# GpSimd multiplies the latent and query tiles by their row scale, in place of VectorE

**Profiler page.** How to read it: one execution, slowest core, us unless ns; L and a number is a source line. 1 busy time by engine, 2 the same in 40 slices (tenths; PEclk the granted TensorE clock), 3 DMA queues, 4 the chain that set the end, 5 groups by cost and what they waited for, 6 DMA issues and landing times.

```text
span 1887.2 us, 33469 instructions
## 1 busy us (share of the span) xinstructions
PE 1770.7 (94%) x12372; PEld 1597.1 (85%) x12372; DVE 914.5 (48%) x2245; ACT 736.9 (39%) x1457; POOL 949.7 (50%) x724
## 2 busy tenths in 40 slices
PE   6996899999999989999899899999989999999988
PEld 6995799988999989989666466656989999999988
DVE  5897799844224255662444444443162222222293
ACT  5555444453544444532132333332252222222332
POOL 4993799966998865644110000001545455555542
PEclk9997999999999999999898999998999999999999
DMA  7321445443445431223002155555312222222201
GB/s 206 101 83 48 132 160 177 158 147 112 157 139 174 157 112 46 89 60 120 1 0 76 44 158 155 163 157 162 125 45 90 90 89 89 75 81 69 88 23 51
DMA packets 183289, 198.55 MB, mean 105 GB/s; under 512 B 32985, under 2 KB 138035, under 8 KB 183170
## 3 DMA queue, kind: packets, MB, share of 16 engines
q1 hardware_dynamic: 178414, 191.92, 32.7%
q10 hardware_dynamic: 4756, 5.04, 0.8%
HBM read 192.14 MB, written 4.79 MB: 104 GB/s over the span
## 4 chain that ended last, share of the span: by engine, by line
PE 77%; DVE 10%; POOL 7%; ACT 3%; issue 3%; DMA 1%; SPq 0%; ACTq 0%; DVEq 0%; POOLq 0%
PE bank L2313 19%; PE bank L2315 19%; PE bank L2314 19%; POOL WL L1339 4%; PE bank L2905 4%; PE bank L2939 3%; PE bank L2863 3%; PE bank L2804 1%; DVE AL L1575 1%; POOL WL L1337 1%; DVE bank L1603 1%; PE bank L2785 1%; DVE AL L1571 1%; DVE X L1613 1%; ACT WH L665 1%
## 5 line engine op out<-in xcount | busy, mean ns | idle before, releaser
L1339 POOL TENSOR_TENSOR WL<-RAW,WH 128x1024 fp32r<-128x1024 f32 (+2 forms) x281 | 593.0, 2118 | 281.1 <-ACT WH L665 279.7
L2313 PE MATMUL bank<-AH,WH 128*128 128x288 f32 x2112 | 640.6, 303 | 43.9 <-DVE AL L1575 16.7
L2314 PE MATMUL bank<-AL,WH 128*128 128x288 f32 x2112 | 630.3, 298 | 0.0
L2315 PE MATMUL bank<-AH,WL 128*128 128x288 f32 x2112 | 629.8, 298 | 0.0
L2313 PEld LDWEIGHTS bank<-AH,WH 128*128 128x128 f32 x2112 | 404.3, 191 | 56.3 <-DVE AL L1575 20.5
L2314 PEld LDWEIGHTS bank<-AL,WH 128*128 128x128 f32 x2112 | 404.8, 192 | 0.7
L2315 PEld LDWEIGHTS bank<-AH,WL 128*128 128x128 f32 x2112 | 404.2, 191 | 0.0
L665 ACT ACTIVATE WH<-RAW 128x1024 fp32r<-128x1024 f32 (+1 forms) x283 | 293.4, 1045 | 278.1 <-PE bank L2315 272.8
L2313 PE MATMUL bank<-BH,WH 128*128 128x288 f32 (+1 forms) x1120 | 338.0, 302 | 13.8 <-DVE S L1624 4.1
L2314 PE MATMUL bank<-BL,WH 128*128 128x288 f32 (+1 forms) x1120 | 334.2, 298 | 0.0
L2315 PE MATMUL bank<-BH,WL 128*128 128x288 f32 (+1 forms) x1120 | 334.2, 298 | 0.0
(11 more groups left out here) (273 smaller groups left out, 2073.0 us busy)
## 6 DMA issues: line engine op xcount, KB each, us to landing
RAW<-in_w_up SPq DMA_DIRECT2D x48, 1024.0 KB, 5.4
RAW<-in_w_down SPq DMA_DIRECT2D x48, 1024.0 KB, 5.0
RAW<-in_cache_kv_latent SPq DMA_DIRECT2D x128, 256.0 KB, 2.8
RAW<-in_conv_pw SPq DMA_DIRECT2D x16, 512.0 KB, 6.8
RAW<-in_conv_pw SPq DMA_DIRECT2D x8, 1024.0 KB, 4.9
RAW<-in_ple_gate SPq DMA_DIRECT2D x8, 1024.0 KB, 5.0
RAW<-in_cache_k_rope SPq DMA_DIRECT2D x128, 32.0 KB, 2.8
RAW<-in_w_o SPq DMA_DIRECT2D x4, 1024.0 KB, 4.9
```

What stands on the lines that cost most here:

```text
L1339: nc.gpsimd.tensor_tensor(dst, src, hi, ALU.subtract).then_inc(lo_done, 1)
L2313: nc.tensor.matmul(out, wh, xh, start=first, stop=False)
L2314: nc.tensor.matmul(out, wh, xl, start=False, stop=False)
L2315: return nc.tensor.matmul(out, wl, xh, start=False, stop=last)
```

**Timings so far.**

- time, median of 3 executions: 1884.16 us
- lowest and highest: 1883.97 and 1888.96 us
- the profiled execution: own time: 1888.96 us
- the profiled execution: span of the trace: 1887.2 us
- TensorE busy, share of the span: 94%
- VectorE, ScalarE, GpSimd busy: 48%, 39%, 50%
- chain that ended last: TensorE, VectorE, GpSimd, ScalarE: 77%, 10%, 7%, 3%
- mean granted TensorE clock: 0.97

**Reference program.**

```python
import jax, jax.numpy as jnp

def rms_norm(x, g):
    xf = x.astype(jnp.float32)
    y = xf * lax.rsqrt(jnp.mean(xf * xf, axis=-1, keepdims=True) + EPS)
    return (y * g.astype(jnp.float32)).astype(x.dtype)
...
def shared_kv(x, pos, kv_in_g, w_dkv, kv_norm_g):
    h = rms_norm(x, kv_in_g)
    ckr = h @ w_dkv
    c_kv = rms_norm(ckr[..., :KV_LORA], kv_norm_g)
    k_rope = rope(ckr[..., KV_LORA:], pos)
    return c_kv, k_rope

def mla_query(h, pos, w_dq, q_norm_g, w_uq, w_uk):
    B, T = h.shape[:2]
    cq = rms_norm(h @ w_dq, q_norm_g)
    q = (cq @ w_uq).reshape(B, T, N_HEADS, QK_NOPE + QK_ROPE)
    q_rope = rope(q[..., QK_NOPE:], pos)
    q_lat = jnp.einsum('bthn,chn->bthc', q[..., :QK_NOPE], w_uk)
    return q_lat, q_rope
...
def run_group(x, ple, pos, conv_prev, past_c, past_kr, W):
    for i in range(DEPTH):                      # DEPTH 2: layer 0 convolution, layer 1 attention
        h = rms_norm(x, W['norm_mix_pre'][i])
        if i < N_A:
            m, st = conformer_conv(h, ...)
        else:
            if j == 0:
                c_kv, k_rope = shared_kv(x, pos, W['kv_in_norm'], W['w_dkv'], W['kv_norm'])
            q_lat, q_rope = mla_query(h, pos, W['w_dq'][j], W['q_norm'][j], W['w_uq'][j], W['w_uk'])
            ...                                 # attention over the prompt, or over the cached pages
            m = mla_output(o_lat, W['w_uv'], W['w_o'][j])
        x = x + rms_norm(m, W['norm_mix_post'][i])
        h = rms_norm(x, W['norm_ff_pre'][i])
        x = x + rms_norm(sq_relu_mlp(h, W['w_up'][i], W['w_down'][i]), W['norm_ff_post'][i])
        x = x + jax.nn.sigmoid(x @ W['ple_gate'][i]) * (ple[i] @ W['ple_proj'][i])
```

**Patch.** The product of a tile and its row scale moves from VectorE to a new function `scale` on GpSimd, which writes one of two buffers `scaled` in SBUF; the row scale of `ck` and `cq` is now kept in SBUF (R2) and no longer in a PSUM bank. VectorE multiplies the `ck` tiles by the gain in a second operation. For `cq` the gain goes into the split: ScalarE applies it as its scale, VectorE in a multiply-and-subtract that reads `scaled` and AH. A buffer is written again when the split, or the gain for `ck`, of two tiles before has been done. On GpSimd's list the 8 `ck` tiles stand among the weight splits of `dq`, and the 12 `cq` tiles among the additions and behind two weight splits of `uq`. PSUM banks 6 and 7 are not used for `cq` any more, and the rotation of KR stands three units earlier on TensorE and VectorE.

```diff
--- before.py
+++ after.py
@@ -207,7 +207,7 @@
 GATE_ORDER = PAIRS
 XG = Order([(g, h, m) for g in range(2) for h, m in GATE_ORDER])
 
-CQ = Order([(h, m) for h in range(2) for m in range(NT["cq"])])
+SC = Order([(s, h, m) for s in ("ck", "cq") for h in range(2) for m in range(NT[s])])
 
 GAINS = [("mix_pre0", KT), ("mix_pre1", KT), ("mix_post0", KT), ("mix_post1", KT), ("ff_pre0", KT), ("ff_pre1", KT),
          ("ff_post0", KT), ("ff_post1", KT), ("dw_bias", KT), ("ln_g", KT), ("ln_b", KT), ("kv_in", KT),
@@ -315,7 +315,7 @@
         sq_done, acc_done, sum_done, root_done, rstd_done = (sem("sq_done"), sem("acc_done"), sem("sum_done"),
                                                              sem("root_done"), sem("rstd_done"))
         row_step = sem("row_step")
-        a_hi, a_lo, x_done, cq_scaled = sem("a_hi"), sem("a_lo"), sem("x_done"), sem("cq_scaled")
+        a_hi, a_lo, x_done, sc_done = sem("a_hi"), sem("a_lo"), sem("x_done"), sem("sc_done")
         x_first, y_scaled = sem("x_first"), sem("y_scaled")
         xg_done, y_out = sem("xg_done"), [sem("y_out0"), sem("y_out1")]
 
@@ -330,7 +330,7 @@
 
         def rstd_row(st, h):
 
-            return bank[5 - h if st == "lv" else 4 + h][:, 0:H] if st in XS + ["lv", "ck", "cq"] else R2[:, h, :]
+            return bank[5 - h if st == "lv" else 4 + h][:, 0:H] if st in XS + ["lv"] else R2[:, h, :]
 
         def scaled_tile_of(st, h, m):
 
@@ -373,7 +373,7 @@
 
         read_before = {"sw": "pw1", "kv": "gate0", "mx": "dkv", "cq": "dq", "ff1": "wo"}
         gain_of = {"x0": "mix_pre0", "ff0": "ff_pre0", "g0": None, "kv": "kv_in", "mx": "mix_pre1",
-                   "cq": None, "ff1": "ff_pre1", "g1": None, "sw": None}
+                   "cq": "q_norm", "ff1": "ff_pre1", "g1": None, "sw": None}
         tokens = [(b * P, P) for b in range(4)] + [(TP, TS)]
         SLABS = {n: s for n, s, *_ in PHASES}
         KR_STEP = 7
@@ -382,6 +382,11 @@
         NSM = len(SM.at)
         OUTS = 5
         MERGES = 5
+
+        def scaled_read(key):
+
+            st, h, m = key
+            return (ck_val, 4 * h + m + 1) if st == "ck" else (a_lo, A(*key))
 
         kvt_done, kvt_used = sem("kvt_done"), sem("kvt_used")
         v_mm, v_used, uk_mm, uk_used, ql_mm, ql_used = (sem("v_mm"), sem("v_used"), sem("uk_mm"), sem("uk_used"),
@@ -566,7 +571,7 @@
                     sp.dma_start(slot(g, 1024 * n, 1024 * n + 1024).rearrange("p (k n) -> p k n", k=4),
                                  w.rearrange("(k p) h n -> p k (h n)", p=P)[:, :, 256 * j:256 * j + 256])\
                         .then_inc(landed[g % RING], 16)
-            sp.wait_ge(rstd_done, RSTD("cq", 1))
+            sp.wait_ge(sc_done, SC("cq", 1, 5))
             sp.dma_start(cmask, io["consts"][:, 128:256]).then_inc(consts, 16)
             sp.dma_start(nmask, io["consts"][0:64, 256:264]).then_inc(consts, 16)
             cache_loads(sp)
@@ -1130,8 +1135,8 @@
                 square("cq", h, m, half(Y, m, h))
 
             def cq_split(h, m):
-                act.wait_ge(cq_scaled, CQ(h, m))
-                split("cq", h, m, bank[6 + m % 2][:, 0:H])
+                act.wait_ge(sc_done, SC("cq", h, m))
+                split("cq", h, m, scaled[:, SC("cq", h, m) % 2, :])
 
             for h in range(2):
                 for m in range(2):
@@ -1363,6 +1368,16 @@
                     pool.wait_ge(acc_done, ACC(st, h, m - 1))
                     nc.gpsimd.tensor_tensor(dst, dst, src, ALU.add).then_inc(acc_done, 1)
 
+            def scale(st, h, m, src):
+
+                if m == 0:
+                    pool.wait_ge(rstd_done, RSTD(st, h))
+                before = prev(SC, (st, h, m), 2)
+                if before:
+                    s, v = scaled_read(before)
+                    pool.wait_ge(s, v)
+                nc.gpsimd.tensor_tensor(scaled[:, SC(st, h, m) % 2, :], src, R2[:, h, :], ALU.mult).then_inc(sc_done, 1)
+
             nc.gpsimd.memset(ones[:], 1.0 / D).then_inc(ones_set, 1)
             nc.gpsimd.memset(eps[:], EPS).then_inc(ones_set, 1)
             nc.gpsimd.memset(V[:, :, 0:CW - 1], 0.0).then_inc(ones_set, 1)
@@ -1533,7 +1548,11 @@
             lo_next(3)
             for h, m in tiles_of("ck"):
                 add("ck", h, m)
-            lo_next(4)
+            lo_next(2)
+            for h in range(2):
+                for m in range(4):
+                    scale("ck", h, m, half(CK, m, h))
+                lo_next()
             for h in range(2):
                 for m in range(2):
                     add("cq", h, m)
@@ -1542,9 +1561,16 @@
             lo_next()
             add("cq", 1, 2)
             lo_next()
-            for m in range(3, 6):
-                add("cq", 1, m)
+            for m in range(6):
+                scale("cq", 0, m, half(Y, m, 0))
+                if m == 2:
+                    add("cq", 1, 3)
+                if m == 4:
+                    add("cq", 1, 4)
+            add("cq", 1, 5)
             lo_next(2)
+            for m in range(6):
+                scale("cq", 1, m, half(Y, m, 1))
             pool.wait_ge(ck_val, 8)
             nc.gpsimd.tensor_copy(CS[:, :, :], CK[:, :, TP:T]).then_inc(cs_done, 1)
             lo_next(8)
@@ -2015,10 +2041,10 @@
             query(1, 4)
 
             def ck_value(h):
-                dve.wait_ge(rstd_done, RSTD("ck", h))
                 for m in range(4):
-                    nc.vector.scalar_tensor_tensor(out=half(CK, m, h), in0=half(CK, m, h), scalar=gain("kv_norm", m),
-                                                   in1=rstd_row("ck", h), op0=ALU.mult, op1=ALU.mult).then_inc(ck_val, 1)
+                    dve.wait_ge(sc_done, SC("ck", h, m))
+                    nc.vector.tensor_scalar(half(CK, m, h), scaled[:, SC("ck", h, m) % 2, :], gain("kv_norm", m), None,
+                                            ALU.mult).then_inc(ck_val, 1)
 
             def ck_split(h):
                 for m in range(4):
@@ -2026,21 +2052,9 @@
                     nc.vector.tensor_tensor(half(BL, m, h), half(CK, m, h), half(BH, m, h).bitcast(F32),
                                             ALU.subtract).then_inc(b_lo, 1)
 
-            def cq_value(h, m):
-                if h or m > 1:
-                    dve.wait_ge(a_lo, A("cq", *((h, m - 2) if m > 1 else (0, m + 4))))
-                nc.vector.scalar_tensor_tensor(out=bank[6 + m % 2][:, 0:H], in0=half(Y, m, h), scalar=gain("q_norm", m),
-                                               in1=rstd_row("cq", h), op0=ALU.mult, op1=ALU.mult).then_inc(cq_scaled, 1)
-
             def cq_split(h):
-                dve.wait_ge(rstd_done, RSTD("cq", h))
-                cq_value(h, 0)
-                cq_value(h, 1)
                 for m in range(6):
-                    dve.wait_ge(cq_scaled, CQ(h, m))
-                    lo("cq", h, m, bank[6 + m % 2][:, 0:H])
-                    if m + 2 < 6:
-                        cq_value(h, m + 2)
+                    lo("cq", h, m, scaled[:, SC("cq", h, m) % 2, :])
 
             ck_value(0)
             query(4, 5)
@@ -2076,10 +2090,9 @@
             rstd("cq", 1)
             heads(2, 4)
             cq_split(1)
-            heads(4, 7)
             dve.wait_ge(rope_in, 16)
             rotate(0, KR)
-            heads(7, 24)
+            heads(4, 24)
             dve.wait_ge(bank_free, freed(UNIT0["uq"] + 23))
             for j in range(4):
                 rotate(1 + j, QR[:, j, :])
@@ -2337,10 +2350,6 @@
                 before = [("lv", 1)] if (st, h) == ("x1", 0) else [k for k in SUMS[:SUMS.index((st, h))] if k[1] == h]
                 if before:
                     pe.wait_ge(rstd_done, RSTD(*before[-1]))
-                    if before[-1][0] == "ck":
-                        pe.wait_ge(ck_val, 4 * before[-1][1] + 4)
-                    if before[-1][0] == "cq":
-                        pe.wait_ge(a_lo, A(*before[-1], 5))
                     if before[-1][0] in XS:
                         pe.wait_ge(x_done, XU(*before[-1], KT - 1))
                     if before[-1][0] == "lv":
@@ -2699,8 +2708,7 @@
             def turn_kv(j):
                 t0, n = tokens[j]
                 pe.wait_ge(rope_step, 4)
-                pe.wait_ge(ck_val, 8)
-                pe.wait_ge(a_lo, A("cq", 1, 5))
+                pe.wait_ge(rstd_done, RSTD("cq", 1))
                 if j:
                     pe.wait_ge(kv_staged, 2 * j)
                 for c in range(4):
@@ -2710,11 +2718,11 @@
 
             product("uq", "cq", 0, 2)
             total("cq", 1)
-            product("uq", "cq", 2, 7)
+            product("uq", "cq", 2, 4)
             pe.wait_ge(rope_in, 16)
             pe.wait_ge(dve_step, KR_STEP)
             rot(0, KR)
-            product("uq", "cq", 7, 8)
+            product("uq", "cq", 4, 8)
             for j in range(5):
                 turn_kv(j)
                 product("uq", "cq", 8 + 3 * j, 11 + 3 * j)
```

**Effect.** Run time went up by 0.65%.

The changed kernel takes 1897.67 us (median of 4 executions, 1896.51 to 1902.9) against 1886.07 us (4 executions of the kernel before); ratio 1.0065, 95% interval 1.004 to 1.0092. It is slower. The forecast of 1890.4 us lies under all four times, and the median lies above the range that was given (1886.0 to 1895.0); the direction was right, the size was about half of what was measured.

What follows compares the result with a forecast made beforehand. TensorE was taken to bound the stage until `uq` needs the split `cq` tiles, then the chain over row scale, scaling and splits. The terms 4.7 + 1.7 - 0.2 = 6.2 us gave 1890.4 us, range 1886.0 to 1895.0.

Steps and rivals of the forecast that it cites:

- The row scale of half 0 comes 4.7 us late: First term, `dq` stage: `ck` products on GpSimd delay weight splits and additions of squares; row scale about 4.7 us later.
- its own parts, about 3 and about 2 us: Within the first term: TensorE stalls about 3 us for `dq` weight splits; late additions of squares cost about 2 us more.
- Half 0 takes 1.7 us more from row scale to last split: Second term, `cq` half 0: GpSimd's products and additions take 6.5 us, splits read two SBUF tiles; 1.7 us over 6.1.
- Half 1 costs about 1 us more, and with the rotation of KR moved forward the two come to -0.2 us: Third term: half 1 costs about 1 us, KR's rotation moves into TensorE's wait; together -0.2 us.
- Nothing behind it absorbs the shift: Behind the three terms: the 6.2 us shift is absorbed by nothing that follows.
- The way to a faster kernel: Weight splits ahead of TensorE, engines overlapping: each half about 0.5 us sooner, rotation saves 0.9; 1882.5 us; faster by over 0.3%: 0.07.

**Why the prediction had the direction right and the size wrong.**

The main cause of the measured loss is GpSimd's list: it was given eight `ck` products ahead of the last two weight splits of `dq` and ahead of the additions that make the row scale of `cq`, while TensorE was waiting for both, and then the six products of each half of `cq` ahead of the splits that `uq` waits for. (The row scale is the row of numbers by which all tiles of a half, 288 tokens, are multiplied; `dq` makes the `cq` tiles and `uq` reads their splits.) The stage from the first `dq` tile to the end of `uq` grew by 12.7 us, and by 10.4 us in a second pair of kernels (both with GpSimd's weight splits of the attention heads done in quarters), whose traces are otherwise equal within 0.4 us and whose medians are 9.5 us apart. With the `ck` products alone on GpSimd the stage grew by 6.3 and 6.6 us in two traces and the time by 0.67% and, in the second comparison, 0.24%; with `cq` alone on GpSimd the stage grew by 3.0 and 6.2 us and the time by 0.07% and 0.11%, with intervals that hold zero; with both the time grew by 0.65% (0.4% to 0.92%). The `ck` part is the larger in all four comparisons, in two of them only just; how the two share the time is known no closer than that.

The step that failed is the size of the terms: they were worked out at full TensorE clock, and with too little for GpSimd's list in half 0. Point by point, in the traces of before and of the changed kernel:

- *The row scale of half 0 comes 4.7 us late.* The mechanism was right and the size too small (its own parts, about 3 and about 2 us, come to 5): 7.7 us in the changed kernel's trace (38.2 for 30.5 us after the first evacuation of `dq`), 5.8 to 7.7 in the five traces with ck on GpSimd in these places. TensorE stood 3.1 us for weight splits, as forecast, and 2.9 us for the last addition, where about 2 had been forecast. What was missing is the clock: after that idle time the granted clock was 0.74 in 816 to 820 us, the sum over the partitions began at 818.53 and the next unit was evacuated at 823.82, 5.3 us, where the same took 3.9 us before. In the other four traces TensorE stood 2.7 us for weight splits and 1.0 to 1.6 us for the last addition, less than forecast, and the row scale was 5.8 to 6.4 us late all the same: there the clock fell already behind the first of these waits (0.50 in the 2 us behind it in the kernel whose additions stand behind all products of half 0). With the weight splits put ahead of all ck products TensorE waited for none of them, but 4.5 us for the last addition, and the row scale came at 37.6 us: the total of GpSimd's work ahead of the last addition binds.
- *Half 0 takes 1.7 us more from row scale to last split.* It took 9.4 us for 6.1, 3.3 more. I had counted two additions at 0.8 us, and not that one of them waits 0.96 us for ScalarE's square, which stands behind a weight split on ScalarE, with the last product behind it. With the additions put behind all six products half 0 took 7.8 us, so 1.7 us were theirs. The other 1.6 us are the way over three engines and two buffers, and both engines reading SBUF, which no run tells apart: a split took 0.95 us beside a product and 0.52 alone, where it had taken 0.45 us with one operand in PSUM. The Trainium skill, "SBUF — State Buffer", section "Who interferes with whom", states that a VectorE instruction with two SBUF inputs contends with a GpSimd one that reads SBUF, and that one with at most one SBUF input does not, outside the two-port performance modes; the trace of these splits agrees.
- *Half 1 costs about 1 us more, and with the rotation of KR moved forward the two come to -0.2 us.* Nearly right: half 1 took 7.6 us for 6.5, and from its last split to the first rotation of QR it was 54.3 for 55.2 us, together +0.2 us.
- *Nothing behind it absorbs the shift.* That held, but the sum had no term for what is added. In TensorE's waits for the splits of half 0 the clock fell to 1.2 GHz (0.50 in 836 to 840 us), and the second `uq` unit took 4.3 us for 2.4; from the last split of half 0 to the row scale of half 1 it was 10.0 us for 8.5. With matmuls put into the waits the clock stayed at 1.00, the unit took 2.4 and this stretch 8.5 us. "TensorE: Matmul & The Clock Gate" of the Trainium skill, section "What's actually happening", states that the half clock is what TensorE falls back to when idle and activity releases it; this trace agrees, 1.5 us here and 1.4 us at the sum before.

The sum in the changed kernel's trace is then 7.7 + 3.3 + 1.5 + 1.1 - 0.9 = 12.7 us, where 4.7 + 1.7 - 0.2 = 6.2 us had been forecast. The whole trace is 15.3 us longer: 4.0 us were won before the stage and 6.6 us lost behind it; neither is shown to belong to the change. The 6.6 us go with a VectorE operation in the attention that took 2.68 us twice in this trace and once in that of before, where it takes 0.49 us otherwise; the changed kernel with matmuls put into the waits had such a long one only once. The measured 11.6 us between the medians fits the stage.

*The way to a faster kernel*, with GpSimd's splits ahead of TensorE and three engines overlapping, was open in no trace: even with cq alone the last split of half 0 came 2.2 and 4.6 us later.

**What to carry to other kernels.**

Before work is moved to an engine that is half idle, lay its list beside the deadlines behind the new work: GpSimd was 50% busy over the span, but had 5.4 us of slack where eight products of 0.8 us were put in, and the work behind them fed two waits of TensorE. A new wait of TensorE can cost more than its length, since the matmuls behind it may run at the lower clock: look in the trace for the same stretch at both levels, and add the difference to the sum (1.4 and 1.5 us here). And where the change costs less than the executions of one kernel differ by (14.6 us among 30 executions here), read the loss from the stage in the trace, in more than one trace, and use the times for the verdict.

**What the runs showed of the hardware.**

- A VectorE operation on a 128x512 tile in SBUF (one tensor input, 0.49 us alone) took 2.68 us when it came up at the seam of two GpSimd splits of 128x1024 and did not get in between them. It began 2.25 or 2.26 us after the start of the first split in fourteen cases in seven traces, eleven long and three short, so what decides lies below what the profile resolves. Each long one put the next such tile off by 5 to 6 us.
- GpSimd splits in quarters brought that operation to 0.81 us, but a run of the quarters end to end held another VectorE operation (128x576 in SBUF) for 3.10 us where it had taken 1.54, and the time did not fall.
- The same instructions of the `cq` part alone gave a stage 6.2 us longer in one trace and 3.0 us in another. In the 20 us from the first split of the tiles that `dq` reads, the granted clock was 0.83 in the first, 1.00 in the second and 0.91 in the kernel before. The draw of the clock is as large as the effects that were sought here.
- No single wait of TensorE in half 0's splits was over 1.1 us, and the clock fell all the same after four of them. After one wait of 2.5 us for a weight split it fell to the lower level in five traces, and in the changed kernel's it stayed at 1.00 after one of 2.6 us at the same place.
